# Half-array stationary tiles in three more experts of a routed SwiGLU, and two experts with other row counts

## The edit

Three things at once. (1) The positions 5 and 6 of the run swap: ranks 4 and 2 become 2 and 4, so the groups are 3, 2, 3, 2, 3, 3, 2, 2. (2) Every 3-group expert but the first (positions 2, 4 and 5) now treats its first two groups as a 2-group expert does, with 64 stationary columns, and only the third group with 32. In the up passes the units 0 to 5 are taken in twos: both units wide, then the third group of both; units 6 and 7 alternate singly. In each strip of `down` the order is rows 0 to 2 wide, rows 0 to 2 of the third group, row 3 wide, row 3 of the third, rows 4 to 6 wide, rows 4 to 6 of the third. (3) Strip 0 of a wide `down` waits for the first transposed group alone. The slot picking uses fewer products, some with 64 columns.

```diff
-    SORTED_AT = [E - 1, 6, 0, 5, 1, 4, 2, 3]
-    groups = [3, 2, 3, 2, 3, 2, 3, 2]
+    SORTED_AT = [E - 1, 6, 0, 5, 1, 2, 4, 3]
+    groups = [3, 2, 3, 2, 3, 3, 2, 2]
...
-        def wide_of(n):
+        WIDE_GROUPS = 2
+        def wide_groups(n):
-            return groups_of(n) == 2
+            return 0 if isinstance(n, int) and n == 0 else WIDE_GROUPS
...
+                    pick(0, range(STRIP), SEQ + 4)
+                    pick(STRIP, range(STRIP), SEQ + 4)
+                    pick(P // 2, range(STRIP, CAP), SEQ + 4)
+                    for h in range(2):
+                        pick(h * P // 2, range(2 * STRIP), SEQ + 2 * PAIR)
                     for j in range(STRIPS):
+                        pick(j * STRIP, range(2 * STRIP, CAP), SEQ + 2 * THIRD).then_inc(slots_picked, 1)
...
+                    order = [(k, g) for k in range(KD) for g in range(many)]
+                    if many > WIDE_GROUPS and wide_groups(n):
+                        for k0 in range(0, KD - 2, 2):
+                            order[k0 * many:(k0 + 2) * many] = ([(k, g) for k in (k0, k0 + 1) for g in range(WIDE_GROUPS)]
+                                                                + [(k, g) for k in (k0, k0 + 1) for g in range(WIDE_GROUPS, many)])
+                    for k, g in order:
+                        if g == 0:
+                            landed(first_unit + k)
...
+                        if g < wide_groups(n):
...  (64 stationary columns, two column tiles)
+                        else:
...  (32 stationary columns, four column tiles)
...
+                    def third_rows(rows, strip, u, done_after):
+                        for r in rows:
+                            for j in range(STRIPS):
+                                ins = block_product(THIRD, r, strip, j, u + (r > MID_ROW - j // 2))
...
-                            marked = r == RUN - 1 or r == MID_ROW - h
+                            marked = many == WIDE_GROUPS and (r == RUN - 1 or r == MID_ROW - h)
...
-                            pe.wait_ge(hT_ready, g_base + 2)
+                            thirds = many - WIDE_GROUPS
+                            pe.wait_ge(hT_ready, g_base + (1 if strip == 0 else 2))
                             for r in range(MID_ROW):
                                 wide_row(r, strip)
+                            if thirds:
+                                pe.wait_ge(hT_ready, g_base + 3)
+                                third_rows(range(0, MID_ROW), strip, u, range(STRIPS // 2, STRIPS))
                             landed(u + 1)
+                            if thirds:
+                                wide_row(MID_ROW, strip)
+                                third_rows(range(MID_ROW, MID_ROW + 1), strip, u, range(0, STRIPS // 2))
+                            for r in range(MID_ROW + thirds, RUN):
...
                                 wide_row(r, strip)
+                            if thirds:
+                                third_rows(range(MID_ROW + 1, RUN), strip, u, range(STRIPS))
```

More of the change, by code:

```diff
@@ L513, in out_bank @@
             return 0 if isinstance(n, int) and n == E - 1 else 6 + block
-        assert groups[E - 1] == 2 and blocks[E - 2] == 2
+        assert groups[E - 1] == 2
         LAST_PIECES = ((0, D // 2 + D), (D // 2 + D, D // 2 + 2 * D), (D // 2 + 2 * D, HALF_RUN))
@@ L1353, in pick_slots, with pick @@
                         gate = sorted_gates[:, :, SORTED_AT[e], :] if number else gates[:, :, 0, :]
-                    def pick(j, g, at):
+                    def pick(first, slots, at):
                         for i in range(TT):
-                            ins = pe.matmul(ps[j * STRIP:(j + 1) * STRIP, 7, at:at + 2], sel[:, c, i, g * STRIP:(g + 1) * STRIP],
-                                            gate[:, i, :], start=i == 0, stop=i == TT - 1, tile_position=(0, j * STRIP))
-                        return ins
-                    for j in range(STRIPS):
[L1362 to L1366, removed]
+                            ins = pe.matmul(ps[first:first + len(slots), 7, at:at + 2], sel[:, c, i, slots[0]:slots[-1] + 1],
+                                            gate[:, i, :], start=i == 0, stop=i == TT - 1, tile_position=(0, first))
+                        return ins
+                    pick(0, range(STRIP), SEQ + 4)
[3 more added lines that the diff above has]
+                        pick(h * P // 2, range(2 * STRIP), SEQ + 2 * PAIR)
+                    for j in range(STRIPS):
+                        pick(j * STRIP, range(2 * STRIP, CAP), SEQ + 2 * THIRD).then_inc(slots_picked, 1)
                 def turn_in(number):
@@ L1379, in up @@
                         pe.wait_ge(summed, 2 * TT * (n - 1))
[L1380 to L1395, removed]
@@ new lines, in up @@
+                    order = [(k, g) for k in range(KD) for g in range(many)]
[6 more added lines that the diff above has]
+                            landed(first_unit + k)
+                        if first_unit == M_W1 and k == 0 and g < 2:
+                            pe.wait_ge((in_act, in_dve)[g], held(pe, n + 1))
+                        if first_unit == M_W3 and k == 0:
+                            pe.wait_ge(silu_ready, g_base + (g + 1))
+                        if g < wide_groups(n):
+                            for b in range(2):
+                                for s in range(2):
+                                    ins = pe.matmul(ps[s * WIDE:(s + 1) * WIDE, 2 * g + b, 0:WIDE_COLS], in_x[:, k, 0:WIDE],
+                                                    ring_cols(first_unit + k, (2 * s + g) * PART + b * WIDE_COLS, WIDE_COLS),
+                                                    start=k == 0, stop=k == KD - 1, tile_position=(0, s * WIDE))
+                                    if g == many - 1 or k == KD - 1:
+                                        ins.then_inc(strip_used[2 * b + s], 1)
+                        else:
@@ L1403, in up @@
                                         ins.then_inc(strip_used[j], 1)
-                        if static and n == E - 1 and first_unit == M_W1:
+                        if static and n == E - 1 and first_unit == M_W1 and g == many - 1:
                             last_sums(k)
-                        if static and n == 0 and first_unit == M_W1 and k == MID_ROW:
+                        if static and n == 0 and first_unit == M_W1 and k == MID_ROW and g == many - 1:
                             pick_slots(0, 0, 0)
@@ L1462, in last_sums @@
                         scatter_pair(n, E - 2, (k - 2 * TT) // 2, True, False)
-                    elif k >= 2 * TT:
+                    elif k >= 2 * TT and blocks_of(E - 2) == 2:
                         scatter_third(n, (k - 2 * TT) // 2, False)
@@ L1482, in block_product @@
                                          tile_position=(0, j * STRIP))
+                    def third_rows(rows, strip, u, done_after):
+                        for r in rows:
+                            for j in range(STRIPS):
+                                ins = block_product(THIRD, r, strip, j, u + (r > MID_ROW - j // 2))
+                                if r == rows[-1] and j in done_after:
+                                    ins.then_inc(strip_used[j], 1)
                     def after_strip(strip):
@@ L1505, in wide_row @@
                                                 ring_cols(u, c0 + at, wide), start=strip == 0 and r == 0 and at == 0,
-                                                stop=strip == STRIPS - 1 and r == RUN - 1 and at > 0, tile_position=(0, h * WIDE))
+                                                stop=strip == STRIPS - 1 and r == RUN - 1 and at + wide == HALF_COLS, tile_position=(0, h * WIDE))
                                 if marked:
@@ L1516, in down @@
                         landed(u)
-                        if wide_of(n):
-                            pe.wait_ge(hT_ready, g_base + 2)
+                        if wide_groups(n):
+                            thirds = many - WIDE_GROUPS
+                            pe.wait_ge(hT_ready, g_base + (1 if strip == 0 else 2))
                             for r in range(MID_ROW):
                                 wide_row(r, strip)
+                            if thirds:
+                                pe.wait_ge(hT_ready, g_base + 3)
+                                third_rows(range(0, MID_ROW), strip, u, range(STRIPS // 2, STRIPS))
                             landed(u + 1)
-                            for r in range(MID_ROW, RUN):
-                                if n == E - 1 and strip == STRIPS - 1 and r > MID_ROW + 1:
+                            if thirds:
+                                wide_row(MID_ROW, strip)
+                                third_rows(range(MID_ROW, MID_ROW + 1), strip, u, range(0, STRIPS // 2))
+                            for r in range(MID_ROW + thirds, RUN):
+                                if static and n == E - 1 and strip == STRIPS - 1 and r > MID_ROW + 1:
```

(6 more changed lines are left out.)

## The computation

```
logits = t @ w_router + b_router           # 256 tokens, 8 experts
top_val, top_idx = top_k(logits, 2)        # softmax of the two -> gates
for e in range(8):
    he  = silu(t @ w1[e]) * (t @ w3[e])    # 1024 -> 3584
    out = out + gates[:, e:e+1] * (he @ w2[e])   # 3584 -> 1024
```

## Baseline

| what | value |
|---|---|
| median of the runs | 1200.61 us |
| profiled execution, its own time | 1200.95 us |
| its span | 1199.1 us |
| TensorE busy | 1169.8 us (98%) |
| mean granted clock of TensorE | 0.998 |
| HBM read | 417.45 MB |
| first product of the first expert | 386.2 us |
| last product of the last expert ends | 1191.2 us |

### Its profile

How to read it: one execution, slowest core, us unless ns; L and a number is a source line. 1 busy time by engine, 2 the same in 40 slices (tenths; PEclk the granted TensorE clock), 3 DMA queues, 4 the chain that set the end, 5 groups by cost and what they waited for, 6 DMA issues and landing times.

```text
span 1199.1 us, 21137 instructions
## 1 busy us (share of the span) xinstructions
PE 1169.8 (98%) x9422; PEld 678.7 (57%) x9423; DVE 348.6 (29%) x605; ACT 262.9 (22%) x396; POOL 57.7 (5%) x115
## 2 busy tenths in 40 slices
PE   8999999999999999999999999999999898999998
PEld 7988888888997444434434434544443352444344
DVE  6977776666995001001001100100100010010000
ACT  5885344335781010000000000000000000000000
POOL 5302300000001000000000000000000000000000
PEclk9999999999999999999999999999999999999999
DMA  7649655554149999999999999999999999999995
GB/s 245 205 167 317 211 194 181 200 181 141 57 175 423 429 423 396 390 432 427 430 426 424 432 427 430 428 429 426 424 433 425 432 427 427 429 426 430 422 426 230
DMA packets 66638, 419.06 MB, mean 349 GB/s; under 512 B 4658, under 2 KB 39087, under 8 KB 50416
## 3 DMA queue, kind: packets, MB, share of 16 engines
q1 hardware_dynamic: 64528, 414.21, 84.9%
q0 software_dynamic: 2016, 3.46, 0.8%
HBM read 417.45 MB, written 2.10 MB: 350 GB/s over the span
## 4 chain that ended last, share of the span: by engine, by line
PE 86%; DMA 7%; DVE 3%; ACT 2%; issue 1%; SPq 0%; DVEq 0%; ACTq 0%
PE ps L1398 23%; PE ps L1390 14%; PE ps L1480 12%; PE ps L1127 7%; DMA w_pair<-in_moe_w_dram 7%; PE ps L1504 7%; PE ps L842 5%; PE ps L844 5%; PE ps L843 5%; PE ps L1132 3%; PE ps L1426 1%; ACT expert_h L1966 1%; PE ps L1413 1%; PE ps L1372 1%; DMA residual<-in_x_dram 0%
## 5 line engine op out<-in xcount | busy, mean ns | idle before, releaser
L1398 PE MATMUL ps<-w_pair,expert_in 128*32 128x384 f32 (+1 forms) x2688 | 255.7, 539 | 4.7 <-DMA w_pair<-in_moe_w_dram 3.6
L1398 PEld LDWEIGHTS ps<-w_pair,expert_in 128*32 128x32 f32 x2688 | 100.1, 110 | 154.7 <-issue 146.8
L1390 PE MATMUL ps<-w_pair,expert_in 128*64 128x448 f32 x896 | 174.2, 545 | 4.5 <-DMA w_pair<-in_moe_w_dram 4.5
L2010 DVE TENSOR_TENSOR w_lo<-w_raw,w_hi 128x2048 fp32r<-128x2048 f32 (+2 forms) x63 | 127.7, 2050 | 36.3 <-ACT w_hi L1580 36.2
L1390 PEld LDWEIGHTS ps<-w_pair,expert_in 128*64 128x64 f32 x896 | 63.2, 138 | 110.2 <-issue 104.1
L1127 PE MATMUL ps<-act_both,w_hi 128*128 128x512 f32 x352 | 122.4, 396 | 0.0
L1480 PE MATMUL ps<-w_pair,expert_h 128*32 128x512 f32 (+1 forms) x1344 | 109.8, 486 | 0.9 <-ACT expert_h L1966 0.9
L1580 ACT ACTIVATE w_hi<-w_raw 128x2048 fp32r<-128x2048 f32 (+2 forms) x62 | 104.3, 1717 | 3.9 <-DMA w_raw<-in_mla_w_in_dram 1.9
L2608 DVE TENSOR_TENSOR expert_h<-expert_h,ps 128x896 f32<-128x896 f32 x20 | 21.7, 1087 | 274.0 <-PE ps L1390 139.1
L1132 PE MATMUL ps<-act_both,w_lo 128*128 128x256 f32 x352 | 91.3, 280 | 0.0
L1480 PEld LDWEIGHTS ps<-w_pair,expert_h 128*32 128x32 f32 x1344 | 47.5, 110 | 63.0 <-issue 51.8
(11 more groups left out here) (408 smaller groups left out, 1403.2 us busy)
## 6 DMA issues: line engine op xcount, KB each, us to landing
w_pair<-in_moe_w_dram SPq DMA_DIRECT2D x57, 3584.0 KB, 36.0
w_pair<-in_moe_w_dram SPq DMA_DIRECT2D x46, 1792.0 KB, 12.7
w_raw<-in_ffn_w_dram SPq DMA_DIRECT2D x33, 1024.0 KB, 5.3
w_ring<-in_moe_w_dram SPq DMA_DIRECT2D x16, 1792.0 KB, 31.5
w_raw<-in_lru_w_in_dram SPq DMA_DIRECT2D x8, 1024.0 KB, 5.8
w_ring_low<-in_moe_w_dram SPq DMA_DIRECT2D x8, 896.0 KB, 25.4
w_ring_high<-in_moe_w_dram SPq DMA_DIRECT2D x8, 896.0 KB, 31.4
w_ring_high<-in_moe_w_dram SPq DMA_DIRECT2D x7, 1024.0 KB, 36.9
```

The costliest lines, as they stand in the source:

```text
L1390: ins = pe.matmul(ps[s * WIDE:(s + 1) * WIDE, 2 * g + b, 0:WIDE_COLS], in_x[:, k, 0:WIDE], ring_cols(first_unit + k, (2 * s + g) * PART + ...
L1398: ins = pe.matmul(ps[j * STRIP:(j + 1) * STRIP, 2 * g + b, 0:wide], in_x[:, k, g * STRIP:(g + 1) * STRIP], ring_cols(first_unit + k, j * P ...
L2010: dve.tensor_tensor(w_lo[s][:, 0:w], raw[s][:, 0:w], w_hi[h][:, 0:w].bitcast(F32), ALU.subtract).then_inc(lo_ready, 1)
```

## Expected

The kernel was taken as bound by its weight stream, TensorE close behind; new stalls use up TensorE's slack and delay the stream, so 1200.95 + 4.4 = 1205.3, or 1205.0 us as median; range 1199.8 to 1211, the forecast's own 1202.3 to 1208.

## On the chip

The kernel needs nearly the same time, 0.47% more.

The changed kernel took 1205.92 us (median of five runs, 1205.06 to 1206.86) against 1200.61 before (five runs): ratio 1.0047, 95% interval 1.0036 to 1.0058, so slower by 4.3 to 7.0 us. The forecast was 1205.0. The profiled execution has a span of 1204.8 us, TensorE busy for 1187.5 of it (1169.8 before) with 8222 product instructions in place of 9422: fewer instructions and more time.

What follows compares the result with a forecast made beforehand.

Steps and rivals of the forecast that it cites:

- The bound: Expert stage: the weight stream decides the end, TensorE at most 1.1 us behind it and with 11.6 us of slack.
- Changes of shape: Wide-narrow switches on TensorE in 3-group experts: 0.145 us each, 39 per expert, 5.7 us per expert, 17 us for three.
- the two bounds of 0.07 and 0.20: Lowest and highest cost in us taken for one change of shape: 2.7 and 7.8 us per expert.
- A: Rival: not slower, changes of shape cost 0.12 us or less, stream sets the end, 1199.8 to 1202.5 us; chance 0.27 including D.
- B: Rival: clearly slower, each change of shape costs 0.18 to 0.20 us, 1208 to 1213 us; chance 0.16.
- The wide form: Wide products in place of narrow in up passes and down: gains zero, -0.3 to +0.3 us per expert.
- Rival C: Faster: the wide form leaves more of SBUF to the weight stream, 5 us, 1196 to 1198 us; chance 0.04.
- The picks: Slot picking with 36 instructions instead of 48 and two more changes of shape: +0.15 us each, bounds -0.15 and +0.4.
- The shorter wait: Down projection's strip 0 waits for one transposed group: saves 0.95 us per 2-group expert, 0.2 per 3-group expert.
- TensorE's sum: End of TensorE's own work if it never waited: 1179.6 before, 1192.7 after, using up all 11.6 us of slack.
- the stream: Weight stream, held back at position 5 by two 3-group experts in a row, ends 4 to 5 us late, at 1193.7.

Runs made afterwards that it cites:

- experiment 1: Kernel before with only the new order of the experts, all groups narrow, old wait and picks: 1199.66 us against 1200.07, ratio 0.9994.
- experiment 4: Changed kernel with each down strip in one wide and one narrow segment, 48 changes of shape fewer: 1200.02 us against 1200.07 for the kernel before.
- experiment 6: Changed kernel with merged down strips (48 changes of shape fewer) and the old slot picking: 1198.17 us against 1200.64 for the kernel before, ratio 0.9980.
- experiment 7: Kernel before with the new order and strip 0 waiting for one transposed group, narrow form: 1198.93 us against 1200.64, ratio 0.9988.
- experiment 2: Changed kernel with the old order of the experts: 1203.29 us against 1200.07 for the kernel before, ratio 1.0029.
- experiment 8: Changed kernel with the old order and up-pass units taken one by one: 1207.45 us against 1200.64 for the kernel before, ratio 1.0055.
- experiment 3: Changed kernel with up-pass units taken one by one, 36 changes of shape more: 1209.94 us against 1200.07 for the kernel before, ratio 1.0084.
- experiment 5: Changed kernel with the old slot picking of 32 stationary columns: 1202.90 us against 1200.64 for the kernel before, ratio 1.0022.

## Afterwards

### Why the prediction was right, step by step

**The bound.** Right. The end belongs to the later of two nearly full resources. Experiments 1, 4, 6 and 7 have very different amounts of TensorE work (115.58, 118.95 and 118.6 us for a 3-group expert) and all start their last strip between 1182.5 and 1184.1. The time rises when TensorE's own work passes the stream (experiments 2 and 8, where TensorE waits for no transfer after 1030), or when TensorE falls so far behind in the middle that it holds the stream back (the changed kernel, experiments 3 and 5).

**Changes of shape.** Right in mechanism and size, and the main cost: 117 changes are 16.8 us of TensorE's time, and the kernel of experiment 4, with 48 of them taken out, shows no loss. Predicted 0.145 each and 39 per expert, 5.7 us; measured 0.144, from 12 more and from 16 fewer, and the segments show it singly (6.16 for 6.01). The reading from the earlier trace rows, first product after the change less last product before it, was worth more than the two bounds of 0.07 and 0.20. Rivals A and B both needed another value. That a smaller sum would have been hidden, as A says (up to 4.7 us per expert), fits experiment 4: its 3-group experts are 3.4 us longer than before the change, and it shows no loss.

**The wide form.** Nothing, as predicted: 24.20 us for a pass of 16 group-units in every kernel. Rival C, a faster stream beside wide products, did not show: in the changed kernel a mixed stretch (625 to 635) runs at 425 GB/s and a wide one (725 to 735) at 424, where a narrow and a wide one had 422 and 433. Neighbouring stretches scatter by more than that: wide ones at 419 and 429 in the kernel before (705 to 715, 725 to 735) and at 413 and 447 in the changed one (705 to 715, 715 to 725). The difference that rival C was built on lies within this scatter.

**The picks.** This term was mis-sized: +0.15 per block predicted, bounds up to 0.4; measured +0.38 in position 0 and 0.37 to 0.44 in the others, 3.2 us for the eight blocks. The sum had seven blocks, 1.05 us. Its price of a change was about right; what it left out is that the wide picks are slower in themselves (experiment 5).

**The shorter wait.** 0.95 per 2-group expert predicted; such an expert went from 82.16 us to 81.03 in experiment 7 (position 1, where nothing else changed), so 1.13. In the changed kernel the last transpose of position 6 ends at 1081.85 and its down projection starts at 1081.84, with no wait left, as forecast. It is worth nothing at the end as long as the stream decides; that it is worth its 1.1 us where TensorE decides, no run shows.

**TensorE's sum and the stream.** Position starts predicted 581.7, 702.9, 784.3, 905.6, 1028.7; measured 582.75, 704.00, 785.47, 906.73, 1029.85: all 1.1 late. Of this 0.6 are the picks of position 0 (0.76 measured, 0.15 in the sum), 0.3 a later start of the stage and 0.1 position 1. The stream, predicted 4 to 5 us late, was 5.8 late (last landing 1195.0), by about the same 1.1. It was lost where the prediction said: the transfer that waits for strip 1 of position 5 lands 12.3 us after its issue against 12.2 worked out, at 1021.6 (1020.2 forecast) where it landed at 1015.9 before, 5.7 late; the one before it is 0.5 late. The rate of the engines falls sooner, to 307 GB/s from 990 to 1000, while the queue in front of them empties; a low rate alone is no late landing yet, as experiment 4 shows too. What is lost by 1021 is still lost at the end. The last product ended at 1196.9, 1.5 later than forecast; the median 0.9. (The sum adds 4.4 us where the paragraph before it had worked out 4.2.)

**Where it was luck.** The total is closer than its parts. Of the forecast's 4.4 us about 1.0 was for picks, taken one for one, and 3.4 for the rest; experiment 5 measures some 3.0 and 2.6. A 2-group expert came out at 81.47 us against 81.4 because 0.3 too little for the picks met 0.2 too little for the shorter wait.

**What the parts are worth.** New order alone: nothing. Stalls and picks in the old order: +3.5. Both together: +5.6, because two slow experts in a row let TensorE fall so far behind that the ring cannot keep the stream full. That the order adds to the stalls is shown twice in the profiles, by 2.1 us (808.3 and 810.4, experiment 2 and the change) and by 2.9 (812.9 and 815.8, experiments 8 and 3); the intervals of the medians touch in both pairs.

### What to carry to other kernels

Where two resources are nearly full, work out the slack between them first (here 11.6 us), then count what an edit adds, stall by stall, against it; a stall of 0.14 us is nothing until it comes 117 times. A change of column tile shape on TensorE is such a stall: sort the products so that each shape runs long, which costs only the order. And a consumer that falls behind a ring delays the producer for good (5.7 us at the first late landing, 5.8 at the last), so put slow consumers apart or let them be short.

### What was not expected of the hardware

A change of tile shape costs 0.13 to 0.15 us whatever stands around it: 0.144 on average between products of 256 to 512 columns, and 0.13 and 0.15 from load to load between products of two columns. Tiny wide products are dear in another way: their loads follow one another every 0.037 us, where narrow ones need 0.010 (experiment 5). And 1200 product instructions fewer saved nothing: two wide units take 6.01 us with 32 instructions, where the narrow form spent four group-units of 1.508 us, or 6.03, with 64.
